# Expert stage of a hybrid decoder trunk: POOL's program written out, row numbers taken from the table's columns

## The chip, the core and the metric

The kernel runs on one core of a Trainium2 chip. The metric is the device time of one execution in microseconds (us). Five engines work side by side on the core, each with its own program, and meet at semaphores: TensorE (PE, its weight loads PEld), VectorE (DVE), ScalarE (ACT), GpSimd (POOL) and SyncE (SP). Transfers are issued by SP, ACT or POOL and carried out by 16 DMA engines. "Granted clock" is the share of full TensorE speed that the chip grants in a stretch; 1.0 is the level of 2.4 GHz and 0.5 that of 1.2 GHz.

## The reference, cut to what matters

A trunk of one layer over 2048 tokens of 1024 numbers: a mixer (gated linear attention beside differential attention), a cross-attention to a memory, a mixture of experts, a final norm. The change touches the experts alone:

```python
def hierarchical_moe(h, ...):               # h: (2048, 1024)
    # top-1 of 4 groups, then top-2 of its 4 experts: 4096 (token, expert) pairs with a gate each
    order = jnp.argsort(e_flat)             # pairs sorted by expert
    ...                                     # each expert's rows padded to blocks of 128
    n_blocks = (a_ + MOE_BLOCK - 1) // MOE_BLOCK + N_EXPERTS
    xs = jnp.zeros((n_rows, h.shape[1])).at[dest].set(h[tok_s])      # gather rows
    def expert_block(args):
        xb, e = args                        # 128 rows, one expert
        hid = jax.nn.silu(xb @ w_g[e]) * (xb @ w_u[e])
        return hid @ w_d[e]
    ys = lax.map(expert_block, ...)
    contrib = ys[dest] * gate_s[:, None]
    return jax.ops.segment_sum(contrib, tok_s, num_segments=t_)      # add back per token
```

## The kernel before

The program is a row of stages with a barrier of all engines between them. The route stage (`route_phase`) sorts the pairs into blocks of 128 rows and leaves four small tables on chip, all with 128 partitions: `rows` (47 columns; column b holds the token numbers that block b reads), `outs` (the rows of the result that it adds to; empty places point at spare rows), `weight` (the gates) and `table` (which expert a block uses, whether it differs from the block before, and how many blocks hold anything). 47 blocks is the most that can be needed (`NBLK`); with these inputs 39 are filled, numbers 0 to 38, and 39 to 46 are empty.

The expert stage (`expert_phase`) walks the 47 blocks. Per block POOL issues an indirect gather (rows of `h4` into `xg`, line 2129); PE turns the 128x1024 tile in eight transposes (`xps`, L2284); ACT and DVE split it into two parts (`xT`); PE multiplies by the gate and up weights (`gups`, three matmuls a product, L2289 to L2291), ACT and DVE make `hid`, PE turns that (`hps`, L2310) and multiplies by the down weights (`yps`); ACT and DVE scale the two halves by the gate column `gcol` into `y` (L2219, L2250); POOL issues an indirect transfer that adds `y` to rows of the result `x3` (L2150). I call that one the scatter. Weights arrive through SP and are rounded on ACT and DVE when the expert changes.

For an empty block PE skips the matmuls (`pe.If(blocks > b)`) but every other step is still done: gather, transposes, `xT`, `hid`, `y`, scatter.

What sets the order: each engine's program is in a fixed order. PE's step b is gate-up of b, turning of b+1, down of b-1, turning of the hidden tile of b. So `y` of block b comes only after the turning of block b+2. POOL's step b is gather of b+2, gate column of b, scatter of b-1. A gather waits until the block two before is turned (`x_turned`), as `xg` has two buffers. A scatter waits until the scatter before it has landed whole (`y_out`), since two of them may add to one row, and until `y` is written (`y_low`, `y_high`). `y_free`, raised at the start of a scatter's turn, lets ACT and DVE write the other buffer of `y`.

POOL's program is a loop of 21 rounds of two blocks, with the first three and the last two blocks written before and behind it. As the block number is a register in the loop, each gather first copies its column of `rows` into a tile of its own, `idx` (L2126), each scatter its column of `outs` into `oidx` (L2145); the transfer waits for the copy's semaphore and takes the row numbers from that tile. The other engines loop over pairs of blocks too.

After the last scatter has landed a barrier follows, and the last stage (`combine_phase`) reads `x3`, norms it and writes the output.

Of the kernel before, what the change touches and what calls it, by code (L numbers as in the profile page):

```python
# [24 lines left out]
I32 = mybir.dt.int32  # L25
U8 = mybir.dt.uint8
ALU = mybir.AluOpType
# [3 lines left out]
P = 128  # L31
# [13 lines left out]
NBLK = (2 * SEQ + EXPERTS * (P - 1)) // P  # L45
# [13 lines left out]
def alloc(nc, ctx, phase):  # L59


    sems = []

    def sb(name, shape, dt=F32):
        return ctx.enter_context(nc.sbuf_tensor(f"{phase}_{name}", shape, dt))

    def ps(name, shape, dt=F32):
        return ctx.enter_context(nc.psum_tensor(f"{phase}_{name}", shape, dt))

    def sem(name):  # L70
        sems.append(nc.alloc_semaphore(name=f"{phase}_{name}"))
        return sems[-1]

    def clear():
        if sems:
            nc.clear_and_free_semaphores(sems)
            nc.all_engine_barrier()

    ctx.callback(clear)
    return sb, ps, sem  # L80
# [1948 lines left out]
def expert_phase(nc, c, h4, w_gate, w_up, w_down, rows, outs, weight, table, x3, raw, first_in):  # L2029
# [13 lines left out]
    with ExitStack() as ctx:  # L2043
        sb, ps, sem = alloc(nc, ctx, "exp")
        wh, wl = sb("wh", [P, ALL], F32R), sb("wl", [P, ALL], F32R)
        xg = [sb(f"xg{u}", [P, D]) for u in range(2)]
        idx = [sb(f"idx{u}", [P, 1], I32) for u in range(2)]
        xT = sb("xT", [P, 2, KC, P], F32R)
        sg, hid = sb("sg", [P, DE]), sb("hid", [P, DE])
        hT = sb("hT", [P, 2, ND, P], F32R)  # L2050
        y = [sb(f"y{u}", [P, D]) for u in range(2)]
        oidx = [sb(f"oidx{u}", [P, 1], I32) for u in range(2)]
        gcol = [sb(f"gcol{u}", [P, 1]) for u in range(2)]
        xps, hps = ps("xps", [P, 2, 512]), ps("hps", [P, DE])
        gups, yps = ps("gups", [P, 2, DE]), ps("yps", [P, 2, 512])
        names = ("x_turned x_hi x_lo gu_mm silu_ok hid_ok h_turned hT_hi hT_lo down_mm y_low y_high "
                 "gu_hi gu_ok dn_hi dn_ok").split()
        s = {n: sem(n) for n in names}
        gu_dma, dn_dma, gu_raw, dn_raw, idx_ok, pool_go, y_out, passed, gate_ok = (sem(n) for n in (
            "gu_dma", "dn_dma", "gu_raw", "dn_raw", "idx_ok", "pool_go", "y_out", "passed", "gate_ok"))  # L2060
        out_idx_ok, y_free = sem("out_idx_ok"), sem("y_free")
        x_in = [sem(f"x_in{u}") for u in range(2)]

        def upto(b, per=1):

            return b * per + per + 1
# [14 lines left out]
        with nc.Block() as block:  # L2081
            @block.sync
            def _(sp):
                def first_step():

                    sp.wait_ge(first_in, 48)
                    e = entry(sp, 0, EXPERT, EXPERTS - 1)
                    with sp.If(e >= 1):
                        load_gate_up(sp, raw, w_gate, w_up, e, gu_dma)
                        load_down(sp, raw, w_down, e, dn_dma)  # L2090
                        sp.wait_ge(gu_dma, 32)
                        sp.wait_ge(dn_dma, 16)
                    with sp.Else():
                        sp.sem_inc(gu_dma, 32)
                        sp.sem_inc(dn_dma, 16)
                    sp.sem_inc(gu_raw, 1)
                    sp.sem_inc(dn_raw, 1)

                def step(b, u, pair, first, last):
                    if first:  # L2100
                        return first_step()
                    e = entry(sp, b, EXPERT, EXPERTS - 1)
                    before = entry(sp, b, BEFORE, NBLK)
                    loads = entry(sp, b, LOADS, EXPERTS)
                    with sp.If(entry(sp, b, CHANGED, 1) >= 1):
                        sp.wait_ge(s["gu_ok"], before * KC + 1)
                        load_gate_up(sp, raw, w_gate, w_up, e, gu_dma)
                        sp.wait_ge(gu_dma, loads * 32)
                        sp.sem_inc(gu_raw, 1)
                        sp.wait_ge(s["dn_ok"], before * ND + 1)  # L2110
                        load_down(sp, raw, w_down, e, dn_dma)
                        sp.wait_ge(dn_dma, loads * 16)
                        sp.sem_inc(dn_raw, 1)
                    with sp.Else():
                        sp.sem_inc(gu_raw, 1)
                        sp.sem_inc(dn_raw, 1)

                steps(sp, step)

            @block.gpsimd  # L2120
            def _(pool):
                def gather(b, u):

                    pool.wait_ge(s["x_turned"], upto(b - 2))
                    pool.sem_inc(pool_go, 1)
                    pool.tensor_copy(idx[u][:], rows[:, bass.ds(b, 1)]).then_inc(idx_ok, 1)  # L2126
                    pool.wait_ge(idx_ok, b + 1)
                    pool.sem_inc(pool_go, 1)
                    pool.indirect_dma_start(out=xg[u][:], out_offset=None, in_=h4[:, :],
                                            in_offset=bass.IndirectOffsetOnAxis(ap=idx[u][:, 0:1], axis=0)  # L2130
                                            ).then_inc(x_in[u], 16)

                def gates(b, u):

                    pool.wait_ge(s["y_low"], upto(b - 2))
                    pool.wait_ge(s["y_high"], upto(b - 2))
                    pool.sem_inc(pool_go, 1)
                    pool.tensor_copy(gcol[u][:], weight[:, bass.ds(b, 1)]).then_inc(gate_ok, 1)

                def scatter(b, u, first=False):  # L2140

                    if not first:
                        pool.wait_ge(y_out, 16 * b)
                    pool.sem_inc(y_free, 1)
                    pool.tensor_copy(oidx[u][:], outs[:, bass.ds(b, 1)]).then_inc(out_idx_ok, 1)  # L2145
                    pool.wait_ge(out_idx_ok, b + 1)
                    pool.wait_ge(s["y_low"], upto(b))
                    pool.wait_ge(s["y_high"], upto(b))
                    pool.sem_inc(pool_go, 1)
                    pool.indirect_dma_start(out=x3[:, :], out_offset=bass.IndirectOffsetOnAxis(ap=oidx[u][:, 0:1], axis=0),  # L2150
                                            in_=y[u][:], in_offset=None, compute_op=ALU.add).then_inc(y_out, 16)

                def step(b, u):
                    gather(b + 2, u)
                    gates(b, u)
                    scatter(b - 1, 1 - u)

                pool.sem_inc(y_free, 1)
                gather(0, 0)
                gather(1, 1)  # L2160
                gather(2, 0)
                gates(0, 0)
                gather(3, 1)
                gates(1, 1)
                scatter(0, 0, first=True)
                step(2, 0)
                with pool.Fori(1, (NBLK - 3) // 2) as pair:
                    step(2 * pair + 1, 1)
                    step(2 * pair + 2, 0)
                for b in (NBLK - 2, NBLK - 1):  # L2170
                    gates(b, b % 2)
                    scatter(b - 1, 1 - b % 2)
                scatter(NBLK - 1, (NBLK - 1) % 2)
                pool.wait_ge(y_out, 16 * NBLK)

            @block.scalar
# [328 lines left out]
```

## Time and profile before

| | us |
|---|---|
| median of 3 runs (2928.41 to 2937.36) | 2931.65 |
| the profiled execution, its own time | 2937.53 |
| its span, first to last instruction | 2935.6 |
| PE busy in the span | 2526.1 (86%) |
| DVE busy | 1221.3 (42%) |
| ACT busy | 962.3 (33%) |
| POOL busy (713 instructions) | 426.9 (15%) |

The share of the span is an average over stages with different limits, so what bounds the expert stage is read from that stage alone. It runs from about 2088 to 2886 us of the span. POOL's waits at semaphores and its issuing of transfers to the moment when the descriptors begin to be written are not counted as busy: the time of an indirect transfer's row (DMA_INDIRECT) is that of writing descriptors, and the data moves behind it. That a transfer landed is seen in the instruction that waited for it.

### The profile page before, as it was taken

To read this page: it belongs to the slowest core of one execution; us is meant where nothing else is said; L and a number is where in the kernel's file an instruction comes from. 1 tells how busy PE (TensorE), PEld (TensorE's weight loads), DVE (VectorE), ACT (ScalarE), POOL (GpSimd) and SP (SyncE) were. 2 spreads that over 40 slices of the span, in tenths; PEclk is the share of its full clock that TensorE was granted. 3 is DMA by queue.
4 is the path that set the end of the run, shared out by engine and by line. 5 is a ranking of instruction groups with operands and counts; after the bars stand their busy time and mean duration, and the time that the engine had idled before them with its cause. 6 is when DMAs were issued, how large, how long until landed. Compare 5 with 4: busy or idle time off the path is not lost. (4 is left out here: it accounts for less than half of the span.)

```text
span 2935.6 us, 40259 instructions
## 1 busy us (share of the span) xinstructions
PE 2526.1 (86%) x13920; PEld 2103.1 (72%) x13920; DVE 1221.3 (42%) x2180; ACT 962.3 (33%) x1759; POOL 426.9 (15%) x713
## 2 busy tenths in 40 slices
PE   7999799997778778799776999996699999999950
PEld 6888688886566566688564888885588888888840
DVE  4222343333667667321023333333554554445432
ACT  4222212111556566300122222221243443434332
POOL 1000011112232322100000000000012221212232
PEclk9999899998889889899888999998699999999975
DMA  6432434453202200433422122112356675657457
GB/s 212 139 120 109 162 133 165 133 169 139 85 21 70 83 10 9 154 136 107 150 72 66 58 86 86 71 72 107 141 163 219 228 229 166 206 175 228 112 108 257
DMA packets 183518, 378.41 MB, mean 129 GB/s; under 512 B 17104, under 2 KB 87024, under 8 KB 181488
## 3 DMA queue, kind: packets, MB, share of 16 engines
q1 hardware_dynamic: 167568, 319.27, 31.2%
q0 software_dynamic: 13536, 49.29, 7.1%
q10 hardware_dynamic: 2304, 8.39, 0.7%
q8 instruction: 69, 1.13, 0.2%
q14 instruction: 41, 0.34, 0.0%
HBM read 259.99 MB, written 116.92 MB: 128 GB/s over the span
## 5 line engine op out<-in xcount | busy, mean ns | idle before, releaser
L2289 PE MATMUL exp_gups<-exp_wh,exp_xT 128*128 128x512 f32 x624 | 250.7, 402 | 4.7 <-DVE exp_wl L2241 3.5
L2290 PE MATMUL exp_gups<-exp_wl,exp_xT 128*128 128x512 f32 x624 | 247.3, 396 | 0.0
L2291 PE MATMUL exp_gups<-exp_wh,exp_xT 128*128 128x512 f32 x624 | 247.1, 396 | 0.0
L2241 DVE TENSOR_TENSOR exp_wl<-raw,exp_wh 128x1024 fp32r<-128x1024 f32 x192 | 220.9, 1219 | 20.5 <-ACT exp_wh L2194 19.3
L844 PE MATMUL mid_job<-hts,mid_w 128*128 128x256 f32 x1536 | 192.0, 283 | 18.3 <-POOLq L645 10.0
L844 PEld LDWEIGHTS mid_job<-hts,mid_w 128*128 128x128 f32 x1536 | 185.6, 190 | 20.7 <-POOLq L645 10.2
L1344 PE MATMUL cross_sc<-wqk,cross_hT 128*128 128x512 f32 x768 | 186.2, 402 | 2.0 <-DVE cross_hT L1704 2.0
L2194 ACT ACTIVATE exp_wh<-raw 128x1024 fp32r<-128x1024 f32 x192 | 185.5, 1054 | 1.4 <-issue 0.4
L445 PE MATMUL front_job<-front_w,hts 128*128 128x512 f32 x768 | 184.6, 398 | 1.4 <-DVE hts L355 1.4
L1344 PE MATMUL cross_acc<-wvo,cross_pT 128*128 128x512 f32 x768 | 183.4, 397 | 0.0
L1169 PE MATMUL diff_tps<-all_ident,diff_pr 128*128 128x128 f32 x544 | 100.1, 302 | 94.7 <-DVE diff_pr L1124 93.7
L1344 PEld LDWEIGHTS cross_sc<-wqk,cross_hT 128*128 128x128 f32 x768 | 145.9, 192 | 36.1 <-DVE cross_hT L1704 2.4
L445 PEld LDWEIGHTS front_job<-front_w,hts 128*128 128x128 f32 x768 | 143.9, 190 | 34.7 <-DVE hts L355 1.8
L1344 PEld LDWEIGHTS cross_acc<-wvo,cross_pT 128*128 128x128 f32 x768 | 143.9, 189 | 32.9
L1344 PE MATMUL out_acc<-out_w,out_oT 128*128 128x512 f32 x720 | 166.9, 391 | 0.0
L1169 PEld LDWEIGHTS diff_tps<-all_ident,diff_pr 128*128 128x128 f32 x544 | 62.5, 148 | 142.4 <-DVE diff_pr L1124 132.6
L1179 PE MATMUL diff_ops<-diff_v,diff_aT 128*128 128x128 f32 x1088 | 157.5, 287 | 0.0
L1062 ACT ACTIVATE diff_pr<-diff_pr,diff_nmx 128x128 f32<-128x128 f32 (+15 forms) x128 | 152.4, 1191 | 4.8 <-DVE diff_nmx L1110 4.8
L1344 PEld LDWEIGHTS out_acc<-out_w,out_oT 128*128 128x128 f32 x720 | 134.1, 188 | 27.2
L1179 PEld LDWEIGHTS diff_ops<-diff_v,diff_aT 128*128 128x128 f32 x1088 | 145.2, 205 | 0.0
L2289 PEld LDWEIGHTS exp_gups<-exp_wh,exp_xT 128*128 128x128 f32 x624 | 117.7, 189 | 32.4 <-DVE exp_wl L2241 3.9
L2291 PEld LDWEIGHTS exp_gups<-exp_wh,exp_xT 128*128 128x128 f32 x624 | 117.6, 188 | 28.8
(313 smaller groups left out, 4423.2 us busy)
## 6 DMA issues: line engine op xcount, KB each, us to landing
raw<-in_w_e_gate SPq DMA_DIRECT2D x16, 2048.0 KB, 13.2
raw<-in_w_e_up SPq DMA_DIRECT2D x16, 2048.0 KB, 18.2
raw<-in_w_e_down SPq DMA_DIRECT2D x16, 2048.0 KB, 9.0
hl<-hts SPq DMA_DIRECT2D x8, 2048.0 KB, 10.3
hts<-hl SPq DMA_DIRECT2D x7, 2048.0 KB, 10.3
front_xin<-in_x SPq DMA_DIRECT2D x16, 512.0 KB, 5.5
hi_d<-mid_qk_hi SPq DMA_DIRECT2D x32, 256.0 KB, 3.7
lo_d<-mid_qk_lo SPq DMA_DIRECT2D x32, 256.0 KB, 4.0
```

The lines of the kernel that those rows point to most:

```text
L445: last = pe.matmul(job[:, j % 4, :], hts[t // 2 % 2][:, a, k, (t % 2) * P:(t % 2 + 1) * P], w[:, b, k, col:col + 512], start=(k == 0 and a ...
L844: last = pe.matmul(job[:, (6 * n + h + h // 2) % 3, m * GT:(m + 1) * GT], w[:, a, k, cols], buffer(n)[:, b, k, :], start=(k == 0 and a == ...
L1062: act.activation(pr[w][m][:, 0:(i + 1) * P], pr[w][m][:, 0:(i + 1) * P], ACT.Exp, scale=-1.0, bias=nmx[w][:, m, chunks(i) - 1:chunks(i)], ...
L1169: last = pe.transpose(tps[:, g % 2, b, :], pr[n % 3][0][:, k * W + b * P:k * W + (b + 1) * P], c.ident[:])
L1179: last = pe.matmul(ops[:, n % 2, 0:DV], aT[:, g % 4, b, :], v[n // NT % 2][:, t, :], start=(t == 0), stop=(t == i))
L1344: last = pe.matmul(dst, left[:, a, k, :], right[:, b, k, cols], start=(n == 0), stop=(n == len(passes) - 1))
L2194: act.activation(wh[:, cols], raw[:, cols], ACT.Copy).then_inc(s[name], 1)
L2241: dve.tensor_tensor(wl[:, cols], raw[:, cols], wh[:, cols].bitcast(F32), ALU.subtract).then_inc(s[name], 1)
L2289: pe.matmul(dst, left[:, 0, k, :], wh[:, cols], start=first, stop=False)
L2290: pe.matmul(dst, left[:, 0, k, :], wl[:, cols], start=False, stop=False)
L2291: return pe.matmul(dst, left[:, 1, k, :], wh[:, cols], start=False, stop=last)
```

## The change

POOL's loop over pairs is gone: 47 steps are written out one after another, in the same order (gather of b+2, gate column of b, scatter of b-1). As b is now a number, the indirect transfers take their row numbers from the columns of `rows` and `outs`, and the copies into `idx` and `oidx`, the four tiles and the two semaphores `idx_ok` and `out_idx_ok` are gone, with one of a gather's two increments of `pool_go`, which nobody waits for. The waits for `x_turned`, `y_low`, `y_high` and `y_out` stay, on constants where the loop had registers. The copy of the gate column stays. The other engines' programs are the same, and in SBUF the tiles behind `idx` move by 64 to 128 bytes.

```diff
             @block.gpsimd
             def _(pool):
-                def gather(b, u):
+                def gather(b):
 
                     pool.wait_ge(s["x_turned"], upto(b - 2))
                     pool.sem_inc(pool_go, 1)
-                    pool.tensor_copy(idx[u][:], rows[:, bass.ds(b, 1)]).then_inc(idx_ok, 1)
-                    pool.wait_ge(idx_ok, b + 1)
-                    pool.sem_inc(pool_go, 1)
-                    pool.indirect_dma_start(out=xg[u][:], out_offset=None, in_=h4[:, :],
-                                            in_offset=bass.IndirectOffsetOnAxis(ap=idx[u][:, 0:1], axis=0)
-                                            ).then_inc(x_in[u], 16)
+                    pool.indirect_dma_start(out=xg[b % 2][:], out_offset=None, in_=h4[:, :],
+                                            in_offset=bass.IndirectOffsetOnAxis(ap=rows[:, b:b + 1], axis=0)
+                                            ).then_inc(x_in[b % 2], 16)
...
-                def scatter(b, u, first=False):
-
-                    if not first:
+                def scatter(b):
+
+                    if b:
                         pool.wait_ge(y_out, 16 * b)
                     pool.sem_inc(y_free, 1)
-                    pool.tensor_copy(oidx[u][:], outs[:, bass.ds(b, 1)]).then_inc(out_idx_ok, 1)
-                    pool.wait_ge(out_idx_ok, b + 1)
                     pool.wait_ge(s["y_low"], upto(b))
                     pool.wait_ge(s["y_high"], upto(b))
                     pool.sem_inc(pool_go, 1)
-                    pool.indirect_dma_start(out=x3[:, :], out_offset=bass.IndirectOffsetOnAxis(ap=oidx[u][:, 0:1], axis=0),
-                                            in_=y[u][:], in_offset=None, compute_op=ALU.add).then_inc(y_out, 16)
+                    pool.indirect_dma_start(out=x3[:, :], out_offset=bass.IndirectOffsetOnAxis(ap=outs[:, b:b + 1], axis=0),
+                                            in_=y[b % 2][:], in_offset=None, compute_op=ALU.add).then_inc(y_out, 16)
...
-                with pool.Fori(1, (NBLK - 3) // 2) as pair:
-                    step(2 * pair + 1, 1)
-                    step(2 * pair + 2, 0)
...
+                for b in range(NBLK):
+                    if b + 2 < NBLK:
+                        gather(b + 2)
+                    gates(b)
+                    if b:
+                        scatter(b - 1)
+                scatter(NBLK - 1)
                 pool.wait_ge(y_out, 16 * NBLK)
```

On POOL, one block of the loop before (the second of a round; L2126 and L2145 copy row numbers, L2129 is the gather, L2138 the gate column, L2150 the scatter):

```order
L2126 ISA
L2126 COPY exp_idx<-rows 128x1
L2127 REGISTER_ALU
L2129 DMA exp_xg<-h,exp_idx 128x1024
L2138 ISA
L2138 COPY exp_gcol<-weight 128x1
L2143 REGISTER_ALU
L2145 REGISTER_ALU
L2145 COPY exp_oidx<-outs 128x1
L2150 DMA x<-exp_y,exp_oidx 2176x1024
L2167 REGISTER_ALU
L2167 COMPARE_AND_BRANCH
```

And two blocks of the changed program at the same place (now L2124 is the gather, L2133 the gate column, L2143 the scatter):

```order
L2124 DMA exp_xg<-h,rows 128x1024
L2133 COPY exp_gcol<-weight 128x1
L2143 DMA x<-exp_y,outs 2176x1024
L2124 DMA exp_xg<-h,rows 128x1024
L2133 COPY exp_gcol<-weight 128x1
L2143 DMA x<-exp_y,outs 2176x1024
```

Three rows a block stand where twelve stood, and both transfers follow a wait directly instead of a copy. At the start of the stage POOL had, ahead of block 0:

```order
L2126 COPY exp_idx<-rows 128x1
L2129 DMA exp_xg<-h,exp_idx 128x1024
L2126 COPY exp_idx<-rows 128x1
L2129 DMA exp_xg<-h,exp_idx 128x1024
```

and has now (x3: the gathers of blocks 0, 1 and 2 in a row):

```order
L2124 DMA exp_xg<-h,rows 128x1024 x3
L2133 COPY exp_gcol<-weight 128x1
L2124 DMA exp_xg<-h,rows 128x1024
L2133 COPY exp_gcol<-weight 128x1
L2143 DMA x<-exp_y,outs 2176x1024
```

The first gather of the stage is now POOL's first instruction in it besides waits. POOL's whole program grows from 525 to 612 rows.

## Rows read from the trace of the kernel before

**Rows 1.** Windows: the expert stage in stretches; columns in the first line.

```profile
core 0: us, PE busy (x) PEld busy (x) DVE busy (x) ACT busy (x) POOL busy (x), PEclk, DMA share, GB/s
2088.00:2100.00 12.00, 2.86 (x10) 2.36 (x11) 3.47 (x4) 4.32 (x6) 3.83 (x7) 0.50 0.37 125
2100.00:2806.00 706.00, 703.99 (x3259) 571.80 (x3258) 346.32 (x385) 291.91 (x385) 135.33 (x189) 1.00 0.60 190
...
2816.00:2886.00 70.00, 15.83 (x68) 13.25 (x68) 22.13 (x33) 18.68 (x33) 21.78 (x34) 0.56 0.55 105
```

**Rows 2.** Waits, 2816 to 2886 us: who, for whom, total us, times, longest.

```profile
POOL exp_oidx L2145 <- DMA x<-exp_y,exp_oidx: 27.1, 8, 5.5
...
PE exp_xps L2284 <- DMA exp_xg<-h,exp_idx: 23.8, 5, 6.2
```

**Rows 3.** Timeline, start of the stage: start, us, instruction, [idle before <- releaser].

```profile
2087.88 0.19 POOL L2126 COPY exp_idx<-rows 128x1 int32<-128x1 int32 x1 [43.63 <-PEq L2277]
2089.07 1.27 POOL L2129 DMA_INDIRECT exp_xg<-h,exp_idx  x1 [1.00 <-POOL exp_idx L2126]
```

**Rows 4.** Timeline, one scatter of a filled block.

```profile
2169.71 0.18 POOL L2145 COPY exp_oidx<-outs 128x1 int32 x1 [6.14 <-DMA x<-exp_y,exp_oidx]
...
2170.57 0.75 DVE L2250 TENSOR_SCALAR exp_y<-exp_yps,exp_gcol 128x512 f32<-128x512 f32 x1 [3.86 <-PE exp_yps L2291]
...
2172.20 1.59 POOL L2150 DMA_INDIRECT x<-exp_y,exp_oidx  x1 [2.31 <-DVE exp_y L2250]
```

**Rows 5.** Timeline, two gathers behind scatters where the filled blocks end.

```profile
2806.11 1.60 POOL L2150 DMA_INDIRECT x<-exp_y,exp_oidx  x1 [11.40 <-DVE exp_y L2250]
...
2809.68 1.00 POOL L2129 DMA_INDIRECT exp_xg<-h,exp_idx  x1 [1.77 <-issue]
...
2814.43 1.09 PE L2284 MATMUL exp_xps<-all_ident,exp_xg 128*128 128x128 f32 x8 [1.28 <-DMA exp_xg<-h,exp_idx]
2814.54 1.61 POOL L2150 DMA_INDIRECT x<-exp_y,exp_oidx  x1 [1.92 <-DVE exp_y L2250]
...
2817.16 1.00 POOL L2129 DMA_INDIRECT exp_xg<-h,exp_idx  x1 [0.81 <-POOL exp_idx L2126]
...
2822.89 1.97 PE L2284 MATMUL exp_xps<-all_ident,exp_xg 128*128 128x128 f32 x8 [6.21 <-DMA exp_xg<-h,exp_idx]
```

**Rows 6.** Timeline, empty blocks, and the stage's last scatter.

```profile
2836.78 1.61 POOL L2150 DMA_INDIRECT x<-exp_y,exp_oidx  x1 [0.87 <-POOL exp_oidx L2145]
...
2837.82 0.77 POOL L2126 COPY exp_idx<-rows 128x1 int32 x1
...
2839.42 1.00 POOL L2129 DMA_INDIRECT exp_xg<-h,exp_idx  x1 [0.83 <-POOL exp_idx L2126]
...
2843.11 0.18 POOL L2145 COPY exp_oidx<-outs 128x1 int32 x1 [2.49 <-DMA x<-exp_y,exp_oidx]
...
2844.24 1.61 POOL L2150 DMA_INDIRECT x<-exp_y,exp_oidx  x1 [0.96 <-POOL exp_oidx L2145]
2844.54 1.97 PE L2284 MATMUL exp_xps<-all_ident,exp_xg 128*128 128x128 f32 x8 [4.61 <-DMA exp_xg<-h,exp_idx]
...
2849.52 0.75 DVE L2250 TENSOR_SCALAR exp_y<-exp_yps,exp_gcol 128x512 f32<-128x512 f32 x1 [1.06 <-issue]
...
2851.61 1.60 POOL L2150 DMA_INDIRECT x<-exp_y,exp_oidx  x1 [0.87 <-POOL exp_oidx L2145]
...
2859.98 1.59 POOL L2150 DMA_INDIRECT x<-exp_y,exp_oidx  x1 [0.86 <-POOL exp_oidx L2145]
...
2874.44 1.57 POOL L2150 DMA_INDIRECT x<-exp_y,exp_oidx  x1 [0.82 <-POOL exp_oidx L2145]
```

**Rows 7.** DMA view, 2816 to 2886 us: issues, count, median us to landing.

```profile
x<-exp_y,exp_oidx POOLq DMA_INDIRECT x9, 6.1
exp_xg<-h,exp_idx POOLq DMA_INDIRECT x5, 5.1
```

**Rows 8.** DMA view, 2852 to 2860 us: the code queue: packets, MB, share.

```profile
q8 instruction: 1, 0.02, 1.0%
```

More of the change, by code:

```diff
@@ L2046, in expert_phase @@
         xg = [sb(f"xg{u}", [P, D]) for u in range(2)]
-        idx = [sb(f"idx{u}", [P, 1], I32) for u in range(2)]
         xT = sb("xT", [P, 2, KC, P], F32R)
@@ L2051, in expert_phase @@
         y = [sb(f"y{u}", [P, D]) for u in range(2)]
-        oidx = [sb(f"oidx{u}", [P, 1], I32) for u in range(2)]
         gcol = [sb(f"gcol{u}", [P, 1]) for u in range(2)]
@@ L2058, in expert_phase @@
         s = {n: sem(n) for n in names}
-        gu_dma, dn_dma, gu_raw, dn_raw, idx_ok, pool_go, y_out, passed, gate_ok = (sem(n) for n in (
-            "gu_dma", "dn_dma", "gu_raw", "dn_raw", "idx_ok", "pool_go", "y_out", "passed", "gate_ok"))
-        out_idx_ok, y_free = sem("out_idx_ok"), sem("y_free")
+        gu_dma, dn_dma, gu_raw, dn_raw, pool_go, y_out, passed, gate_ok = (sem(n) for n in (
+            "gu_dma", "dn_dma", "gu_raw", "dn_raw", "pool_go", "y_out", "passed", "gate_ok"))
+        y_free = sem("y_free")
         x_in = [sem(f"x_in{u}") for u in range(2)]
@@ L2121, in _, with gates @@
             def _(pool):
-                def gather(b, u):
+                def gather(b):
                     pool.wait_ge(s["x_turned"], upto(b - 2))
                     pool.sem_inc(pool_go, 1)
-                    pool.tensor_copy(idx[u][:], rows[:, bass.ds(b, 1)]).then_inc(idx_ok, 1)
-                    pool.wait_ge(idx_ok, b + 1)
-                    pool.sem_inc(pool_go, 1)
-                    pool.indirect_dma_start(out=xg[u][:], out_offset=None, in_=h4[:, :],
-                                            in_offset=bass.IndirectOffsetOnAxis(ap=idx[u][:, 0:1], axis=0)
-                                            ).then_inc(x_in[u], 16)
-                def gates(b, u):
+                    pool.indirect_dma_start(out=xg[b % 2][:], out_offset=None, in_=h4[:, :],
+                                            in_offset=bass.IndirectOffsetOnAxis(ap=rows[:, b:b + 1], axis=0)
+                                            ).then_inc(x_in[b % 2], 16)
+                def gates(b):
                     pool.wait_ge(s["y_low"], upto(b - 2))
@@ L2137, in gates @@
                     pool.sem_inc(pool_go, 1)
-                    pool.tensor_copy(gcol[u][:], weight[:, bass.ds(b, 1)]).then_inc(gate_ok, 1)
-                def scatter(b, u, first=False):
-                    if not first:
+                    pool.tensor_copy(gcol[b % 2][:], weight[:, b:b + 1]).then_inc(gate_ok, 1)
+                def scatter(b):
+                    if b:
                         pool.wait_ge(y_out, 16 * b)
                     pool.sem_inc(y_free, 1)
-                    pool.tensor_copy(oidx[u][:], outs[:, bass.ds(b, 1)]).then_inc(out_idx_ok, 1)
-                    pool.wait_ge(out_idx_ok, b + 1)
                     pool.wait_ge(s["y_low"], upto(b))
@@ L2149, in scatter @@
                     pool.sem_inc(pool_go, 1)
-                    pool.indirect_dma_start(out=x3[:, :], out_offset=bass.IndirectOffsetOnAxis(ap=oidx[u][:, 0:1], axis=0),
-                                            in_=y[u][:], in_offset=None, compute_op=ALU.add).then_inc(y_out, 16)
[L2153 to L2156, printed above, removed]
-                pool.sem_inc(y_free, 1)
[L2159 to L2166, printed above, removed]
-                with pool.Fori(1, (NBLK - 3) // 2) as pair:
-                    step(2 * pair + 1, 1)
-                    step(2 * pair + 2, 0)
[L2170 to L2173, printed above, removed]
+                    pool.indirect_dma_start(out=x3[:, :], out_offset=bass.IndirectOffsetOnAxis(ap=outs[:, b:b + 1], axis=0),
+                                            in_=y[b % 2][:], in_offset=None, compute_op=ALU.add).then_inc(y_out, 16)
+                pool.sem_inc(y_free, 1)
+                gather(0)
+                gather(1)
+                for b in range(NBLK):
[5 more added lines that the diff above has]
+                scatter(NBLK - 1)
                 pool.wait_ge(y_out, 16 * NBLK)
```

## The prediction

> **What bounds the kernel now.** I read the windows of the expert stage first, then the waits of the stretch in which PE is idle, then the timeline of that stretch. In the windows [rows 1] the reader is to see three parts. From 2100 to 2806 us PE is busy 703.99 of 706 us at granted clock 1.00: the 39 filled blocks are PE's, and POOL (135.33 us busy) has slack. From 2088 to 2100 PE is busy only 2.86 of 12 us, from 2816 to 2886 only 15.83 of 70 us. The change can act in those 82 us and nowhere else; the stages before and behind hold no indirect transfer.
>
> In the last stretch the longest wait is POOL's, for a scatter to land: 27.1 us in 8 times; next PE's, for a gather: 23.8 us in 5 [rows 2]. The timeline [rows 6] shows which of the two sets the pace. The copy of `outs` starts at 2843.11, the moment its predecessor scatter is down, and the scatter behind it at 2844.24; the next is at 2851.61. So scatter, landing, copy, scatter is a closed chain: eight empty blocks, from the scatter of the last filled block at 2814.54 [rows 5] to the last at 2874.44 [rows 6], take 59.90 us, 7.49 each. I call it chain A. PE's wait belongs to a second ring, chain B: `y` of block b needs the turning of b+2, whose gather goes out just behind the scatter of b-2. From the timeline [rows 6]: scatter 2836.78, its gather 2839.42, turned from 2844.54, DVE's half of `y` done at 2849.52 + 0.75 = 2850.27, used by the scatter at 2851.61. B needs 13.49 us for two blocks before the issue of its scatter, A takes 14.83 for the same two; A leads, but not by much.
>
> **Filled blocks.** 94 copies of 128x1 and 21 rounds of loop control go. None of it is waited for here: a filled block's scatter starts after `y` (the copy at 2169.71 is over long before DVE's `y` ends at 2171.32 [rows 4]), and a gather that goes out earlier finds its tile turned a block later, behind PE's queue. Value nothing; the cover is PE's 703.99 us. Were the cover gone, the cost would still not be positive, as gathers only move forward.
>
> **What a removed copy is worth on the path.** The price that stays is to be read where a filled block ends [rows 4]. There the row numbers lay ready and the scatter waited for `y` alone: from `y` done (2171.32) to the scatter's first descriptor (2172.20) passed 0.88 us. All 39 scatters that waited for `y` in this way show 0.84 to 0.88. That is POOL's own issuing of an indirect transfer behind a wait, and the changed program has the same wait directly ahead of the same instruction. The path with a copy is 1.13 us from the copy's start to the scatter (2843.11 to 2844.24), so the copy itself accounts for 1.13 - 0.88 = 0.25. Ahead of the copy: the scatter of 2836.78 lands by the median of 6.1 [rows 7] at 2842.88, 0.23 before the copy starts; two waits stay in that stretch, I take 0.10 of it as gained. So 0.35 us a scatter on chain A, with bounds of 0 (the issue merely hides the copy) and 1.13 (the issue goes with it).
>
> **Sum, start of the stage.** The first copy starts at 2087.88, the first gather at 2089.07 [rows 3]: 1.19 us, of which 0.88 stays. Gain 0.31, all on the path, as PE, ACT and DVE wait for block 0. Bounds 0 and 1.19. The second and third gather move too, but block 1 is turned behind block 0's matmuls.
>
> **Sum, empty blocks.** By chain A alone 8 x 0.35 = 2.8. But two blocks of A would then take 14.83 - 0.70 = 14.13, and B wants 13.49 + 0.88 = 14.37 if its gather lands when it does now. So what is late next is the gather. The last gather is that of block 46, for `y` of 44: the first six intervals (three pairs) go by B and gain 14.83 - 14.37 = 0.46 a pair, 1.4 together; the last two go by A, 0.7. Together 2.1.
>
> Does the gather land earlier? The copy at 2837.82 [rows 6] gone, it can start when the scatter's descriptors are written, 2836.78 + 1.61 = 2838.39 instead of 2839.42, 1.0 earlier. Two gathers speak against a gain [rows 5]: one went out 3.57 us behind its scatter (2806.11, 2809.68), the next 2.62 (2814.54, 2817.16), and both were ready for PE 8.3 us behind that scatter (2814.43, 2822.89). Nearly a microsecond of earlier issue bought nothing; the gather stood behind the scatter's data. The Trainium skill says the same as a rule ("DMA: Bandwidth & Descriptors", section "Two DMAs through the same engine are not ordered"): within one queue of one DMA engine descriptors start in order. By that rule B stays at 14.37 and the sum at 2.1; without it the gather would come up to 1.0 earlier and A would lead again, 2.8. I take 2.1 by the rows.
>
> **Code.** POOL's program is longer. One code packet falls into 2852 to 2860 [rows 8], the stretch of the scatter of 2851.61, whose interval to the next is 8.37 us (to 2859.98) against 7.37 for the one before (2844.24 to 2851.61): about 1.0 for a block of code that crosses a scatter. The Trainium skill says ("Runtime: NRT & Kernel Launch", section "Instruction fetch mechanics") that code streams in blocks of 256 instructions, mostly hidden, and that a taken branch out of the window stalls. An estimate from that page: one block more for POOL's growth. By the rows alone: 0 if it loads during filled blocks, where PE covers it, 1.0 if during the empty ones. The empty blocks are a small part of POOL's program; I take 0 and keep 1.0 as bound.
>
> **Sum.** 0.31 + 2.1 = 2.4 us. Against the profiled execution (2937.53, span 2935.6 and 1.9 around it): 2935.1. That execution lies 5.9 above the median of the runs shown, on work that the change does not touch, so the forecast takes 2.4 off the median: 2931.65 - 2.4 = 2929.2.
>
> **Rivals.**
> - *The issue goes with the copy.* If the 0.88 us were the row numbers being waited for, A would lose 1.13 a scatter. For: every indirect transfer here has a copy before it, so no row shows one without. Against [rows 4]: the copy was over 2.3 us before and 0.88 stayed. Then B sets the pace: 14.83 - 13.49 = 1.34 a pair, three pairs 4.0, the last two 2.3, the start 1.19: 7.5, 2924.2. If the gather came earlier too: 8 x 1.13 + 1.19 = 10.2, 2921.4. Chance 0.10, 0.03 of it the far end.
> - *Nothing arrives.* The gather, issued earlier, costs the scatter's landing what the copy gave, or a code block meets an empty block: 2.4 - 1.0 to 2.4 - 2.4. For: both go through POOL's queue. Against [rows 5]: the order of issue. 2930.3 to 2931.7, say 2931. Chance 0.14.
> - *Reading row numbers out of the wide tables is slow.* The descriptors of a scatter are written in 1.6 us, of a gather in 1.0 [rows 6], both from a packed tile; no row shows them written from a column among 47. If each scatter took longer to write, A would grow by it eight times. Speaking against: the copies read the same columns, 128x1 in 0.18 [rows 4]. It decides from 2.1 / 8 = 0.26 us a scatter, where the gain is gone; with as much again as it takes now (1.6) it is 8 x 1.6 + 0.7 at the start - 2.4 = 11.1 slower, 2942.8. Chance 0.05.
>
> **How the numbers follow.** A measurement of this kernel tells about 0.3% (8.8 us) from no change. Forecast 0.71, the rivals 0.10, 0.14, 0.05. The forecast and "nothing arrives" lie within 0.3%, as does most of the first rival; faster by more than 0.3% needs its far end or a shift of the runs, whose spread is 9 us: 0.09. Slower by more needs the third or such a shift: 0.07. Same: 0.84. The range goes from the first rival (2924.2, less some 1.5 for the spread of a median of three) to 2931.7 with 3 for that spread: 2922.5 to 2934.5. The likeliest case by itself: 2927 to 2931.5.
>
> **What would show it.** Right: the rows of `idx` and `oidx` are gone; scatter to scatter in the empty blocks falls from 7.4 to about 7.1 to 7.2; a scatter still starts 0.84 to 0.9 us behind the later of landing and `y`; gathers start 2.4 us instead of 3.5 behind an empty block's `y` and land 7.5 to 8.3 behind the scatter's start as now; PE stays at 704 of 706 us in the filled blocks; the first gather starts about 0.9 behind the barrier. Wrong: scatter intervals under 6.8 (the issue was the copy's), DMA_INDIRECT rows longer than 1.0 and 1.6 (the columns are slow), more intervals like the 8.37 with the code packet, or a change of PE's time in the filled blocks.

## The result and the profile after

The changed kernel takes 2921.6 us (median of 7 runs, 2911.92 to 2922.31), the one before 2934.47 (median of 7 on the same chip). The ratio is 0.9948, 95% interval 0.9932 to 0.9964: 0.5% faster, 13 us by the medians, where 2.4 had been forecast. (A second comparison, below, gave 17 us, ratio 0.9937.) The profiled execution of after took 2911.92, 9.7 below its median; so what is compared here are stretches of the two profiles, not their totals. The page's first part, after:

```profile
span 2910.1 us, 39776 instructions
...
PE 2504.4 (86%) x13920; PEld 2100.4 (72%) x13920; DVE 1221.8 (42%) x2180; ACT 961.4 (33%) x1759; POOL 401.6 (14%) x619
```

POOL lost 25 us of busy time, as meant. But PE lost 21.7 too (2526.1 before), with the same 13920 matmuls. The windows of after, cut at the same places of the program as in [rows 1]:

```profile
core 0: us, PE busy (x) PEld busy (x) DVE busy (x) ACT busy (x) POOL busy (x), PEclk, DMA share, GB/s
2084.70:2096.70 12.00, 2.92 (x10) 2.41 (x11) 3.52 (x4) 4.37 (x6) 3.34 (x4) 0.50 0.39 132
2096.70:2785.80 689.10, 687.18 (x3259) 572.28 (x3257) 346.46 (x385) 291.58 (x385) 113.85 (x113) 1.00 0.61 194
2795.80:2861.30 65.50, 15.83 (x68) 13.22 (x68) 22.08 (x33) 18.42 (x32) 19.11 (x21) 0.54 0.57 113
```

The middle row is the finding. The 39 filled blocks, with the same 3259 matmul rows, the same clock of 1.00 and PE full in both, last 689.10 instead of 706.00 us. From the first gate-up matmul to the last down matmul it is 696.71 instead of 713.60: 16.9 us less. The last row is 4.5 us shorter, the first is the same. These sum to 21.4; the remaining 4.1 us between the two profiled spans arise ahead of the stage (3.3) and in the last one (0.8), which the change does not touch. Of the last row's 4.5 us, about 1 is one late landing in before's profile (the interval of 8.37 us in [rows 6]: its scatter landed 7.2 us behind its start, the others 6.0 to 6.2).

Where each filled block got shorter is seen in PE's timeline, in the run of 24 down matmuls of one block. Columns: start, us, instruction. Before:

```profile
2400.34 0.40 PE L2290 MATMUL exp_yps<-exp_wl,exp_hT 128*128 128x512 f32 x1
2400.58 0.39 PE L2291 MATMUL exp_yps<-exp_wh,exp_hT 128*128 128x512 f32 x1
...
2405.48 0.40 PE L2291 MATMUL exp_yps<-exp_wh,exp_hT 128*128 128x512 f32 x1
```

After:

```profile
2407.67 0.40 PE L2272 MATMUL exp_yps<-exp_wl,exp_hT 128*128 128x512 f32 x1
2407.91 0.39 PE L2273 MATMUL exp_yps<-exp_wh,exp_hT 128*128 128x512 f32 x1
...
2412.67 0.39 PE L2273 MATMUL exp_yps<-exp_wh,exp_hT 128*128 128x512 f32 x1
```

Twenty-two steps lie between the first and the last row: 5.14 us before, 233.6 ns each; 5.00 after, 227.3 ns each. Over all such pairs of the trace the median step is 233 ns before and 227 after, in the gate-up products (48 a block) as in the down products (24). From a block's first transpose to the next block's it is 18.12 us before and 17.68 after; 72 matmuls by 6.1 ns are those 0.44 us, and 39 blocks of them 17 us. No wait went: a matmul became cheaper.

What the change did to these matmuls is to move tiles. In the list of places of the built programs the weights `wh` and `wl` (the moving operand) start 352 bytes past a multiple of 512 in each partition, in both kernels. `xT` and `hT` (the stationary operand, loaded 512 bytes a partition at a time) start at 416 before, 64 bytes off, and at 352 after, since the two `idx` tiles ahead of them are gone. All rows of these tiles are multiples of 512 bytes long, so the relation is the same for each matmul of a product. That is theory A: the pace depends on the place of the stationary against the moving tile. Its rival is that POOL does it: fewer instructions, or earlier gathers, disturb PE's reads less.

The empty blocks of after, from the timeline, beside [rows 6]:

```profile
2808.28 1.60 POOL L2143 DMA_INDIRECT x<-exp_y,outs  x1 [3.83 <-DVE exp_y L2232]
2808.93 1.97 PE L2266 MATMUL exp_xps<-all_ident,exp_xg 128*128 128x128 f32 x8 [3.79 <-DMA exp_xg<-h,rows]
2810.19 0.99 POOL L2124 DMA_INDIRECT exp_xg<-h,rows  x1 [0.31 <-issue]
...
2813.62 0.75 DVE L2232 TENSOR_SCALAR exp_y<-exp_yps,exp_gcol 128x512 f32<-128x512 f32 x1 [0.76 <-issue]
...
2815.35 1.60 POOL L2143 DMA_INDIRECT x<-exp_y,outs  x1 [3.97 <-DMA x<-exp_y,outs]
2816.40 1.97 PE L2266 MATMUL exp_xps<-all_ident,exp_xg 128*128 128x128 f32 x8 [4.65 <-DMA exp_xg<-h,rows]
...
2820.74 0.75 DVE L2232 TENSOR_SCALAR exp_y<-exp_yps,exp_gcol 128x512 f32<-128x512 f32 x1 [0.41 <-issue]
...
2822.35 1.60 POOL L2143 DMA_INDIRECT x<-exp_y,outs  x1 [3.91 <-DVE exp_y L2232]
...
2849.95 1.54 POOL L2143 DMA_INDIRECT x<-exp_y,outs  x1 [5.08 <-DMA x<-exp_y,outs]
```

The scatters now wait in turn for the landing of the one before (chain A) and for `y` (chain B). The waits of that stretch say the same, against 27.1 us for the landing alone in [rows 2]:

```profile
POOL x L2143 <- DVE exp_y L2232: 17.7, 4, 5.1
POOL x L2143 <- DMA x<-exp_y,outs: 17.0, 4, 5.1
```

And the start of the stage, beside [rows 3]: one row where two stood.

```profile
2085.36 1.26 POOL L2124 DMA_INDIRECT exp_xg<-h,rows  x1 [44.47 <-DVEq L2208]
```

### The profile page after: what moved, and what is told of

The parts are those of the page before. It is cut to its first block and busy times, and to the rows that moved or that the text cites. A ratio compares the mean times of both kernels' runs of the same rounds, so it can differ in the third digit from the quotient of the medians.

```text
span 2910.1 us, 39776 instructions
## 1 busy us (share of the span) xinstructions
PE 2504.4 (86%) x13920; PEld 2100.4 (72%) x13920; DVE 1221.8 (42%) x2180; ACT 961.4 (33%) x1759; POOL 401.6 (14%) x619
## 5 line engine op out<-in xcount | busy, mean ns | idle before, releaser
L2143 POOL DMA_INDIRECT x<-exp_y,outs x47 | 75.1, 1599 | 589.7 <-DVE exp_y L2232 543.7
L1344 PEld LDWEIGHTS out_acc<-out_w,out_oT 128*128 128x128 f32 x720 | 134.2, 188 | 27.1
L2271 PEld LDWEIGHTS exp_gups<-exp_wh,exp_xT 128*128 128x128 f32 x624 | 117.9, 189 | 28.3 <-DVE exp_wl L2223 3.9
```

The costliest lines, as they stand in the source:

```text
L1344: last = pe.matmul(dst, left[:, a, k, :], right[:, b, k, cols], start=(n == 0), stop=(n == len(passes) - 1))
L2271: pe.matmul(dst, left[:, 0, k, :], wh[:, cols], start=first, stop=False)
```

## The experiments

Steps from matmul to matmul are medians over the trace, worked out as above; a block's time is from first transpose to first transpose. Runs shown with a ratio were timed against the kernel before on the same chip.

**The change in two halves.** First the changed program with the four dropped tiles still allocated, so that everything lies where it lay before:

```diff
+        idx = [sb(f"idx{u}", [P, 1], I32) for u in range(2)]
         xT = sb("xT", [P, 2, KC, P], F32R)
...
+        oidx = [sb(f"oidx{u}", [P, 1], I32) for u in range(2)]
         gcol = [sb(f"gcol{u}", [P, 1]) for u in range(2)]
```

> The changed kernel with the tiles idx and oidx still allocated where they were, used by nothing, so that xT, hid, hT and y lie where they lay before (64 bytes further than in the changed kernel). Theory addresses (the place of the stationary tiles xT and hT against the weights sets the pace of the matmuls): a filled block takes 18.12 us again instead of 17.68, 39 blocks 17 us more than the changed kernel; time 4 to 5 us below the kernel before, what the empty blocks gave. Theory POOL (the copies and the loop's control on POOL held PE up): a filled block stays at 17.68 and the time is that of the changed kernel, 12 to 21 us below before.

Measured: 2936.61 us against 2938.4, ratio 0.9995 (0.9984 to 1.0006); 18.12 us a block, steps of 233 ns. The 4 to 5 us expected from the empty blocks did not show in the time: 1.8, with an interval that includes zero. Its row of gate-up matmuls (times after the colon: shortest, median, longest, ns; a matmul's row is longer than the step, as the next one starts before it ends: 394 goes with a step of 233, 389 with 227):

```profile
L2273 PE MATMUL exp_gups<-exp_wh,exp_xT x624: 393/394/796, 2101.0 to 2799.2; 128*128 128x512 f32 x156
```

The other half, the old loop with its copies, the four tiles allocated last:

```diff
-        idx = [sb(f"idx{u}", [P, 1], I32) for u in range(2)]
...
-        oidx = [sb(f"oidx{u}", [P, 1], I32) for u in range(2)]
         gcol = [sb(f"gcol{u}", [P, 1]) for u in range(2)]
+        idx = [sb(f"idx{u}", [P, 1], I32) for u in range(2)]
+        oidx = [sb(f"oidx{u}", [P, 1], I32) for u in range(2)]
```

> The kernel before, loop and copies and all, with idx and oidx allocated behind the other tiles of the stage, so that xT, hid, hT and y lie where the changed kernel has them. Theory addresses: 17.68 us a filled block, 17 us below the kernel before, the empty blocks at 7.4 to 7.5 us as before. Theory POOL: 18.12 us a filled block and the time of the kernel before.

Measured: 2921.06 us, ratio 0.9944 (0.9926 to 0.9963); 17.68 us a block, 227 ns. Its empty blocks take 7.15 us each (57.22 for eight), less than the 7.4 to 7.5 expected: the loop's tail varies from profile to profile.

```profile
L2289 PE MATMUL exp_gups<-exp_wh,exp_xT x624: 387/389/796, 2102.5 to 2784.1; 128*128 128x512 f32 x156
```

So the measured gain comes with the places alone, in a kernel whose POOL program is the old one, and POOL's new program without them gives none that the timing can tell from zero. The rival falls.

**The loop's share.** POOL written out, the copies kept, the tiles in their old places:

```diff
-                with pool.Fori(1, (NBLK - 3) // 2) as pair:
...
+                for b in range(NBLK):
...
+                    pool.tensor_copy(idx[b % 2][:], rows[:, b:b + 1]).then_inc(idx_ok, 1)
```

> POOL's program written out but with both copies kept, tiles where they were before. Theory addresses: 18.12 us a filled block. Empty blocks: a scatter still starts 1.15 to 1.2 us behind its predecessor's landing as in the last blocks of before that stand outside the loop, so 7.2 to 7.3 us a block, 1 to 2 us below before in all; if the loop and not the copies cost the time there, 6.95 as in the changed kernel, 4 below before. Theory POOL, by the loop's control: 17.68 us a filled block, 17 below before; by the copies: 18.12.

Measured: 2936.47 us, ratio 0.9993 (0.9983 to 1.0003); 18.12 us a block. Beside 2936.61 without the copies, neither the loop nor the copies have a share that a time shows. In the empty blocks the trace shows both. From the landing of one scatter to the start of the next pass 1.28 to 1.36 us in the loop of before and 1.16 to 1.21 in its last blocks, written behind the loop; 1.16 to 1.23 here; and 0.91 to 0.95 in after, where the landing was what the scatter waited for. So a copy costs about 0.25 us and the loop 0.08 to 0.16. A block takes 7.09 us (56.71 for eight), below the 7.2 to 7.3 expected, since the scatters land 5.9 us behind their start on the mean, and those of before 6.1 with the late one left out.

**One tile at a time.** Is it one of the two tiles, or both? Unused tiles put `xT` back 64 bytes off and keep `hT` matched:

```diff
+        gap_a = sb("gap_a", [P, 16])
         xT = sb("xT", [P, 2, KC, P], F32R)
...
+        gap_b = sb("gap_b", [P, 112])
         hT = sb("hT", [P, 2, ND, P], F32R)
```

> The changed kernel with 64 bytes left free ahead of xT and 448 more ahead of hT: xT lies 64 bytes off the weights' place modulo 512, as before, hT on it again. Theory addresses: the gate-up matmuls (48 a block) follow each other at 233 ns, the down matmuls (24) at 227; a filled block takes 17.68 + 48 x 0.006 = 17.97 us. If the tiles' distance in bytes counted and not the remainder, the down matmuls are slow too: 18.12. Theory POOL: 17.68.

Measured: 17.97 us a block, 233 ns in the gate-up products and 227 in the down products, in one kernel:

```profile
L2273 PE MATMUL exp_gups<-exp_wh,exp_xT x624: 393/394/792, 2105.5 to 2798.1; 128*128 128x512 f32 x156
...
L2273 PE MATMUL exp_yps<-exp_wh,exp_hT x312: 389/389/492, 2134.8 to 2812.6; 128*128 128x512 f32 x156
```

Each product follows its own stationary tile. (`hid` moves with `xT`, and `y` with `hT`, in all these kernels; neither is an operand of these products.) The time of the one execution is 2934.38 us.

**Which places are fast.** The same two gaps with other sizes (64 and 96 numbers, then 8 and 104):

> The kernel after, with unused tiles of 256 bytes ahead of xT and 384 bytes ahead of hT: xT then stands 256 bytes from the weights modulo 512, hT 128 bytes. Theory A (the pace of a matmul depends on the place of its stationary tile against its moving one, with a period of 256 bytes): the gate-up products keep 227 ns from matmul to matmul, the down products go at about 232 ns, as the matmuls of the cross stage do, whose tiles stand 128 bytes apart; a filled block takes 17.68 us + 24 x 0.005 us = 17.80 us. Theory B (the period is 512 bytes): the gate-up products go back to 233 ns too, 17.68 + 48 x 0.006 + 24 x 0.005 = 18.09 us a block, and the kernel loses some 16 of its 17 us. Theory C (any place but the old one is fast): 227 ns in both and 17.68 us.

Measured: 227 ns and 232 ns, 17.82 us a block, 2929.28 us in its one execution. A tile 256 bytes off is as fast as a matched one, so the period is 256 bytes, not 512; 128 off costs 5 ns. Theory C falls.

```profile
L2273 PE MATMUL exp_gups<-exp_wh,exp_xT x624: 389/389/792, 2106.3 to 2793.0; 128*128 128x512 f32 x156
...
L2273 PE MATMUL exp_yps<-exp_wh,exp_hT x312: 390/394/497, 2135.1 to 2807.7; 128*128 128x512 f32 x156
```

> The kernel after, with unused tiles of 32 bytes ahead of xT and 416 bytes ahead of hT: xT then stands 32 bytes behind the weights modulo 512, hT 64 bytes before them (the old place was 64 behind). If only an exact match counts, both products go at 232 to 233 ns and a block takes 18.1 us; if what counts is the 64-byte line in which the tile starts, the weights being 32 bytes into one, xT's 32 bytes cross into the next line and the gate-up products are slow all the same; if a half line is forgiven, the gate-up products keep 227 ns and only the down products fall to 233: 17.68 + 24 x 0.006 = 17.82 us a block. Theory C (any place but the old one is fast): 17.68 us.

Measured: 233 ns at 32 bytes behind (no forgiveness), but 229 ns at 64 bytes before, where 233 had been expected; 18.01 us a block, 2933.11 us in its one execution. The sign of the offset matters, which theory A in the simple form did not say.

**Relation or address.**

```diff
+        gap_w = sb("gap_w", [P, 16])
         wh, wl = sb("wh", [P, ALL], F32R), sb("wl", [P, ALL], F32R)
```

> The kernel after, with an unused tile of 64 bytes ahead of the weights' tiles, so that weights, xT and hT all stand 64 bytes further on: xT begins at the very address that it had in the kernel before, and so does hT. Theory A (the place of one tile against the other decides): 227 ns in both products, 17.68 us a block, some 2921 us. Theory D (the address of xT and hT itself decides): 233 ns, 18.12 us a block, some 2937 us.

Measured: 2921.0 us in its one execution, 227 ns in both products, 17.72 us a block, with `xT` and `hT` at the addresses of the kernel before. The relation decides, not the address.

```profile
L2272 PE MATMUL exp_gups<-exp_wh,exp_xT x624: 389/389/792, 2101.8 to 2784.9; 128*128 128x512 f32 x156
...
L2272 PE MATMUL exp_yps<-exp_wh,exp_hT x312: 389/389/494, 2130.7 to 2799.3; 128*128 128x512 f32 x156
```

**The same remedy elsewhere.** Three other stages multiply with tiles that do not match:

```diff
-        w = sb("w", [P, 2, KC, W1], F32R)
+        gap_w = sb("gap_w", [P, 16])
+        w = sb("w", [P, 2, KC, W1 + 48], F32R)
...
+        gap_w = sb("gap_w", [P, 16])
         w = sb("w", [P, 2, KC, W2], F32R)
...
+        gap_h = sb("gap_h", [P, 96])
         hT3, pT = (sb(n, [P, 2, KC, P], F32R) for n in ("hT3", "pT"))
```

> The kernel after, with the same remedy in three other stages: 64 bytes ahead of the mixing stages' weights (their stationary and moving tiles, 64 bytes apart before, then match modulo 512), rows of the first stage's weights padded from 6208 to 6400 bytes so that they keep their place from row to row, and 384 bytes ahead of the cross stage's hT3 and pT (128 bytes off before, then matched). Theory A: in the middle stage 128x512 matmuls fall from 233 to 227 ns (384 of them) and 128x256 ones from 118 to about 114 (1536), in the cross stage from 232 to 227 ns (1536), in the first stage half of the 128x512 ones from 233 to 227 (384) and 128x256 ones from 118 to 114 (768): 2.3 + 6 + 7.7 + 2.3 + 3 = some 21 us if TensorE bounds all three stages, 10 to 21 us with the waits that they have: 2900 to 2912 us. Theory E (only the expert stage is bound by its matmuls, or the clock gives the gain back there): 2918 to 2925 us, the spacing falling all the same. Theory C (any place but the expert stage's old one is fast): nothing moves, 2921 us.

Measured: 2906.53 us, ratio 0.99 (0.9882 to 0.9918), faster than both kernels, in the range of theory A. But the sum behind the range was wrong in its parts. In the cross stage the step fell to 227 ns, and the stage from first to last score matmul from 404.3 to 395.6 us. In the middle stage the 128x512 step fell to 227, but the 128x256 ones, where the weights are stationary and the tokens move, rose from 118 to 120 (both rows of it here, first of after, then of this kernel):

```profile
L844 PE MATMUL mid_job<-hts,mid_w x1536: 275/280/583, 340.1 to 701.3; 128*128 128x256 f32 x192
```

```profile
L846 PE MATMUL mid_job<-hts,mid_w x1536: 278/283/583, 340.0 to 703.7; 128*128 128x256 f32 x192
```

The stage lasts 371.2 us against 368.9 to 372.1 in two profiles of after, no difference. In the first stage the half of the 128x512 matmuls that now match fell from 232 to 227 ns, although every second of its rows is 256 bytes off modulo 512; the other half, whose stationary tile now lies 64 bytes before the weights, fell to 229. That is the period of 256 and the cheap 64 before once more, in another stage. Its 128x256 ones rose to 120, and the stage lasts 308.1 us against 308.9 and 309.3. The last batch takes this apart; its first two kernels weigh POOL's part once more, the changed kernel and the loop with its tiles last (the edit above), side by side:

> The kernel after, timed beside the next kernel on one chip. Theory A with the prediction's price for POOL: 2.4 us shorter than the kernel with the loop and the copies whose tiles stand last (below), since both have the tiles in the fast places; from the tails of the profiles so far (first to last accumulating transfer of the nine empty blocks: 55.4 to 56.4 us in seven kernels without the copies, 57.22 and 59.90 in two with the loop) 1.3 to 4 us. If POOL's part is worth nothing: the same within 1 us.

> The kernel before, its loop and copies kept, with the four tiles of the row numbers allocated last, so that xT and hT stand where the change puts them: 17.68 us a block. Its time stands 1.3 to 4 us above that of the kernel after if POOL's part is what the tails show, 2.4 us by the prediction, and within 1 us of it if POOL's part is worth nothing. Its nine empty blocks take 57 to 60 us from the first accumulating transfer to the last, if the loop's tail is the longer one.

Measured: 2922.17 us, ratio 0.9937 (0.9923 to 0.995), and 2923.57 us, ratio 0.9942 (0.9929 to 0.9956). The difference of 1.4 us has the expected sign, but five runs each, which spread over 6 to 7 us, don't separate it from zero. The tails do show it. Loop:

```profile
2802.19 1.61 POOL L2150 DMA_INDIRECT x<-exp_y,exp_oidx  x1 [1.81 <-DVE exp_y L2250]
...
2860.54 1.57 POOL L2150 DMA_INDIRECT x<-exp_y,exp_oidx  x1 [0.82 <-POOL exp_oidx L2145]
```

Written out:

```profile
2804.55 1.60 POOL L2143 DMA_INDIRECT x<-exp_y,outs  x1 [4.92 <-DVE exp_y L2232]
...
2860.81 1.54 POOL L2143 DMA_INDIRECT x<-exp_y,outs  x1 [4.97 <-DMA x<-exp_y,outs]
```

58.35 us and 56.26 for the eight intervals. Three profiles with the loop have 57.22, 58.35 and 59.90 (mean 58.5), ten without the copies 55.4 to 56.5 (mean 56.0), the one written out with the copies 56.7.

The remedy without the middle stage's gap, and in the cross stage alone:

> The kernel with the remedy in the other stages, less the middle stage's 64 bytes. There 1536 matmuls of 128x256 took 130.9 ns on the mean with the remedy and 127.4 without, which is 5.4 us lost, and 384 of 128x512 went from 237.6 to 232.6, 1.9 us won. If the middle stage is bound by TensorE: 3 us shorter than with the remedy in all three, about 12 to 14 us shorter than the kernel after. If the stage waits elsewhere: no difference from the kernel with all three.

Measured: 2908.88 us, ratio 0.9894 (0.9879 to 0.9909), not told apart from the kernel with all three; the 3 us did not come. The middle stage lasts 371.3 us: it does not go by the step of its matmuls.

> The kernel after with 384 bytes ahead of hT3 and pT alone. The cross stage took 404.3 us from its first score matmul to its last in the kernel after and 395.6 with the remedy: 8.8 us shorter than the kernel after, with 1536 matmuls at 227 instead of 232 ns. If the gain of the kernel with all three came from the first and the middle stage instead: 2 us or less.

Measured: 2910.3 us, ratio 0.9902 (0.9887 to 0.9918), 11.9 below the changed kernel of the same batch, 8.6 of it in the stage, which takes 395.7 us against 404.3; the other 3.3 lie within the 6.3 us by which the runs of the changed kernel spread. One pad of 384 bytes gives most of what the three give. The score products of after and of this kernel:

```profile
L1344 PE MATMUL cross_sc<-wqk,cross_hT x768: 387/393/795, 1589.1 to 1993.0; 128*128 128x512 f32 x192
```

```profile
L1344 PE MATMUL cross_sc<-wqk,cross_hT x768: 387/389/797, 1595.6 to 1990.9; 128*128 128x512 f32 x192
```

## Why the prediction was wrong

The time, 2921.6 us, fell out of the range of 2922.5 to 2934.5. Step by step:

- **Filled blocks, "value nothing": this step failed.** It took PE's 703.99 us as a cover behind which POOL's edits disappear, which they did, and as a constant, which it was not; from that it said that the change can act in 82 us of the stage and nowhere else. That the tiles behind `idx` move by 64 bytes stood in the description of the change and was not priced. It is worth 0.44 us a block, 16.9 us in all: with the tiles kept no gain is left that the times show, with the tiles moved and nothing else it is all there. "A change of PE's time in the filled blocks" was on the list of what would prove the prediction wrong.
- **The price of the issue stays: right.** In 36 of the 39 filled blocks, and in the empty ones that waited for `y`, a scatter still begins 0.86 to 0.89 us behind it (2820.74 + 0.75 to 2822.35: 0.86); three filled blocks show 0.91, 1.10 and 1.16. The rival "the issue goes with the copy" had 2921.4 us as its far end, 0.2 from the time that was measured. That is luck: the issue is still there, and nearly all of the gain comes from the filled blocks. The stage's last interval, 6.65 us (to 2849.95), lies under the 6.8 that was to tell of a lost issue, but 0.91 us stay there between landing and scatter, and the landing itself came 0.34 earlier than before's.
- **The price of a copy: right.** From the landing to the next scatter the path took 1.28 to 1.36 us in the loop's empty blocks and takes 0.95 now: 0.33 to 0.41 less, where 0.35 was taken (0.25 for the copy, 0.10 ahead of it).
- **The gather is late next: right, its size off.** Gathers start 1.91 us behind a scatter (2808.28, 2810.19) instead of 2.64, and are ready 7.6 to 8.1 behind it, as before: nothing bought by the earlier issue. The Trainium skill says ("DMA: Bandwidth & Descriptors", section "Two DMAs through the same engine are not ordered") that within one queue of one DMA engine descriptors start in order; these rows agree. But chain B takes 13.96 to 14.07 us for two blocks where 14.37 was expected. From turned tile to `y` done it needs 5.44 and 5.09 us (2808.93 to 2814.37, 2816.40 to 2821.49), where 5.73 was carried over from [rows 6]; DVE's idle time by "issue" ahead of `y` fell from 1.06 to 0.76 and 0.41. The difference is that of one row: DVE's sequencer reads the block's entry of `table` ahead of `y` (L2070, now L2068), in 0.95 us there and in 0.65 and 0.30 here. Why the read takes longer at some times is not shown.
- **Sum of the tail, 2.1, and of the start, 0.31:** 2.5 by the means of the tails above. The first gather starts 0.39 us earlier behind the end of DVE's row that writes `outs` (1.73 instead of 2.12). From there to the first gate-up matmul the three profiles with the loop take 12.16 to 12.28 us, the ten without copies 11.65 to 12.12 (mean 11.8): 0.4, though only 0.04 in the profile of after itself. Together 2.9 against 2.4; the times give 1.8 (places kept, against before) and 1.4 (the last pair), neither told from zero. The rival "nothing arrives" is thus spoken against by the traces and not by the times.
- **Wide tables are slow: no.** The descriptors take 1.60 us and 0.99, as before. **Code:** 0 was right; the bound of 1.0 is not borne out. Two code packets fall into the tail of every profile, before's as much as after's, in its sixth and seventh interval. The sixth lasts 8.37 us in before and 6.86 in after; it is also the one of 7.74 in the second profile of after. It ranges from 6.83 to 8.37 over all profiles, so the packet alone does not set it; the three longest, 8.12 to 8.37, go with a landing 7.1 to 7.2 us behind the scatter, whose cause stays open.
- **The base.** The median of three from which 2.4 was taken, 2931.65, lies 2.8 to 7.5 us below the four later medians of the same kernel (2934.47, 2938.4, 2935.72, 2939.14).

What stays open is the mechanism: why 256 bytes, why 64 before costs 2 ns and 64 behind 6, and why 128x256 matmuls with the weights stationary are 2 ns slower where the tiles match.

## What to carry to other kernels

An edit that drops or adds a small tile moves every tile behind it, so compare the places of stationary and moving operands before and after as a part of the change, and keep the places fixed when you want to time the rest of it. A PE that is 99.7% busy at full clock is no constant: read the step from one matmul's start to the next, and if equal shapes step differently in two stages (here 227, 232 and 233 ns), try a pad. Whether a faster step shortens a stage depends on what bounds it: the expert and cross stages gave nearly all of it, the middle stage nothing.

## What the runs showed of the hardware

A 128x512 matmul of this kernel with a 128x128 stationary tile, at granted clock 1.0, steps by 227 ns where both tiles start at the same place modulo 256 bytes in their partitions, and by 232 to 233 where the stationary one lies 32 (gate-up products alone), 64 or 128 bytes (down products and cross stage) behind, 229 where it lies 64 before (down products, and half of the first stage's). Moving both leaves the step, moving one by less than 256 bytes changes it. The Trainium skill ("SBUF — State Buffer", section "A bandwidth-pool intuition that's wrong (but worth ruling out)") gives TensorE a second, independent read port for weight loads. By that alone the place of the one tile against the other would not matter; the measurement differs by 6 ns a matmul, and it decides.
